# Idle cores kept on, and key/value blocks spread among the query blocks

### What is the reference?

```python
def rms_norm(x, g):
    return x * lax.rsqrt(jnp.mean(x * x, axis=-1, keepdims=True) + EPS) * g

# layer 0
z = rms_norm(h, norm_g[0]) @ w_in_ab[0]            # 4096 -> q 2048, k 256, v 256, gate_a 2048, u 2048, gate_b 2048
y_a = window_attention(q, k, v, rel_bias, sinks) * silu(gate_a)     # 32 heads, 4 key/value heads, window 128
y_b = multiscale_pool(u, w_pool, pool_scale) * silu(gate_b)
h = h + concat([y_a, y_b]) @ w_out_ab[0]
# layer 1
val, glu_gate, gate_c = split(rms_norm(h, norm_g[1]) @ w_in_c[0], 3)
y_c = conformer_conv(val, glu_gate, ...) * silu(gate_c)             # depthwise conv of 31 taps, layer norm
h = h + y_c @ w_out_c[0]
out = rms_norm(h, final_norm_g)[:, 16:]
```

### What does the change do?

Three things change together. Odd cores no longer skip everything: their VectorE clears one partition of the ring buffer (20480 elements) and multiplies it by itself 55 times, each time waiting for the one before. Each key/value chunk now comes right behind the four query chunks that use the same rows of the input, in the stream and on TensorE; the sums of squares move from bank 7 to bank 5, since banks 6 and 7 now hold the key/value sums all through the query unit. ScalarE issues the loads of the matrices, columns and bias once the query chunks up to the twelfth are used, ahead of its square root.

```diff
--- before.py
+++ after.py
@@ -25,6 +25,7 @@
 CORES = 8
 WORKERS = CORES // 2
 NEW = SEQ // WORKERS
+HOLD = 55
 TG = 32
 GROUPS = 3
 OWN = GROUPS * TG
@@ -50,11 +51,13 @@
 
 UNITS = {"q": (1, 32), "kv": (1, 8), "ga": (1, 32), "gb": (1, 32), "u": (1, 32), "pool": (1, 4), "out0": (2, 32),
          "val": (2, 32), "gate": (2, 32), "gc": (2, 32), "out1": (2, 32)}
-STAGES = (("q", 0), ("kv", 0), ("ga", 0), ("gb", 0), ("u", 0), ("out0", 0), ("out0", 1), ("val", 0), ("gate", 0),
+STAGES = (("q", 0), ("ga", 0), ("gb", 0), ("u", 0), ("out0", 0), ("out0", 1), ("val", 0), ("gate", 0),
           ("val", 1), ("gate", 1), ("gc", 0), ("gc", 1), ("out1", 0), ("out1", 1))
 NCH = {name: n for name, (_, n) in UNITS.items()}
 CHUNKS = sum(k * n for k, n in UNITS.values())
 POOL_AFTER = ("out0", 0, 7)
+
+KV_AFTER = {("q", 0, 4 * j + 3): j for j in range(UNITS["kv"][1])}
 
 COLS = {}
 NCOL = 0
@@ -71,6 +74,8 @@
     for name, k in STAGES:
         for j in range(NCH[name]):
             order.append((name, k, j))
+            if (name, k, j) in KV_AFTER:
+                order.append(("kv", 0, KV_AFTER[name, k, j]))
             if (name, k, j) == POOL_AFTER:
                 order.extend(("pool", 0, i) for i in range(NCH["pool"]))
     return order
@@ -270,6 +275,7 @@
         out_ready = [sem(f"out_ready{n}") for n in range(2)]
         out_done = sem("out_stored")
         dve_step = sem("dve_step")
+        held = sem("held")
 
         block = ctx.enter_context(nc.Block())
 
@@ -350,28 +356,29 @@
 
                     pe.wait_ge(ones_set, 3)
                     pe.wait_ge(sq_total, 1)
-                    nc.tensor.matmul(ps[:, 7, 0:KEYS], ones[:, :], sq_all[:, 0:KEYS], start=True, stop=True)
+                    nc.tensor.matmul(ps[:, 5, 0:KEYS], ones[:, :], sq_all[:, 0:KEYS], start=True, stop=True)
                     for g in range(GROUPS):
                         for s in range(STRIPS):
                             at = OWN_AT + TG * g
-                            nc.tensor.matmul(ps[TG * s:TG * s + TG, 7, KEYS + g:KEYS + g + 1], sq_all[:, at:at + TG],
+                            nc.tensor.matmul(ps[TG * s:TG * s + TG, 5, KEYS + g:KEYS + g + 1], sq_all[:, at:at + TG],
                                              ones[:, 0:1], start=True, stop=True)
                     for i in range(2):
                         at = KEYS + GROUPS + i
-                        mm = nc.tensor.matmul(ps[:, 7, at:at + 1], sq_all[:, P * i:P * i + P], ones[:, 0:1],
+                        mm = nc.tensor.matmul(ps[:, 5, at:at + 1], sq_all[:, P * i:P * i + P], ones[:, 0:1],
                                               start=True, stop=True)
                     mm.then_inc(sq_summed, 1)
 
-                def keys_values():
-
-                    def nothing(bank, first):
-                        return nc.tensor.matmul(ps[:, bank, :], ones[:, :], zero[:, :].broadcast_to([P, STRIP]),
-                                                start=first, stop=not first)
-
-                    pe.wait_ge(var_ready, 1)
-                    nothing(6, True)
-                    nothing(7, True)
-                    for j in range(NCH["kv"]):
+                def nothing(bank, first):
+                    return nc.tensor.matmul(ps[:, bank, :], ones[:, :], zero[:, :].broadcast_to([P, STRIP]),
+                                            start=first, stop=not first)
+
+                def keys_values(j):
+
+                    def task():
+                        if j == 0:
+                            pe.wait_ge(ones_set, 3)
+                            nothing(6, True)
+                            nothing(7, True)
                         c = place("kv", 0, j)
                         landed(c)
                         for kk in range(4):
@@ -388,6 +395,7 @@
                             nothing(6, False)
                             mm = nothing(7, False)
                         mm.then_inc(chunks_used, 1)
+                    return task
 
                 def turn(bank, src, done, *waits):
                     def task():
@@ -471,10 +479,10 @@
 
                 every = tuple(range(GROUPS))
                 unit("q", 0, 0, own_x, every, ready={4 * g: (xg_ready, g + 1) for g in range(8)},
-                     hooks={14: [input_sums]})
-                keys_values()
+                     hooks={**{4 * g + 4: [keys_values(g)] for g in range(7)}, 14: [input_sums]})
+                keys_values(7)()
                 pe.wait_ge(mats_in_s, 16)
-                unit("ga", 0, 3, own, every, ready={0: (hn_ready, 4)}, hooks={
+                unit("ga", 0, 3, own, every, free=((var_ready, 1),), ready={0: (hn_ready, 4)}, hooks={
                     2: [turn(6, q[:, 0, :], q_turned, (q_copied, 1), (kT_ready, 1))],
                     3: [turn(7, q[:, 1, :], q_turned, (q_copied, 2), (v_ready, 1))],
                     6: [turn(6, q[:, 2, :], q_turned, (q_copied, 3), (qT_ready, 1))],
@@ -548,7 +556,15 @@
 
         @block.vector
         def _(dve):
-            with dve.If(dve.value_load(works_in, min_val=0, max_val=1) == 1):
+            works = dve.value_load(works_in, min_val=0, max_val=1)
+            with dve.If(works == 0):
+                idle = raw[0:1, :, :]
+                nc.vector.memset(idle, 0.0).then_inc(held, 1)
+                for i in range(HOLD):
+                    dve.wait_ge(held, i + 1)
+                    nc.vector.tensor_tensor(idle, idle, idle, ALU.mult).then_inc(held, 1)
+                dve.wait_ge(held, HOLD + 1)
+            with dve.If(works == 1):
                 steps = 0
 
                 def after(ins):
@@ -648,7 +664,7 @@
                 nc.vector.tensor_reduce(sq_all[:, 0:KEYS], sq_sum.rearrange("p g t -> p t g"), AX.X, ALU.add)\
                     .then_inc(sq_total, 1)
                 dve.wait_ge(sq_summed, 1)
-                variance(ps[:, 7, 0:SUMS], root0)
+                variance(ps[:, 5, 0:SUMS], root0)
                 i = after(inverse_root(1, root0))
                 dve.wait_ge(dve_step, i)
                 nc.vector.tensor_copy(rcol[:, :], root0[:, 2, KEYS:SUMS]).then_inc(rstd0_ready, 1)
@@ -792,12 +808,12 @@
                         act.wait_ge(sq_added, g - 1)
                     nc.scalar.activation(sq[:, g % 2, :, :], xT[:, 4 * g:4 * g + 4, :], ACT.Square)\
                         .then_inc(sq_ready, 1)
-                root(1, root0)
-
-                act.wait_ge(chunks_used, end("q", 0))
+                act.wait_ge(chunks_used, place("q", 0, 12))
                 act.dma_start(mats[:, :, :], mats_in).then_inc(mats_in_s, 16)
                 act.dma_start(cols[:, EARLY:], cols_in[:, EARLY:]).then_inc(cols_in_s, 16)
                 act.dma_start(bias, bias_in).then_inc(bias_in_s, 16)
+                root(1, root0)
+                act.wait_ge(chunks_used, end("q", 0))
                 act.wait_ge(rstd0_ready, 1)
                 for g in range(GROUPS):
                     nc.scalar.activation(q[:, g, :], ps[:, g, :], ACT.Copy, scale=rcol[:, g:g + 1]).then_inc(q_copied, 1)
```

### What did one profiled run look like?

The page is one execution under the profiler, slowest core; times in us unless marked ns, Lnnn a source line. Parts: engine busy times, 40 slices in busy tenths (PEclk is TensorE's granted clock), DMA queues, the critical chain, the costliest instruction groups (busy, mean ns, idle before and its releaser), DMA issues.

```text
span 1323.1 us, 22838 instructions; the slowest of 8 cores (6.9 to 1323.1 us)
## 1 busy us (share of the span) xinstructions
PE 1204.6 (91%) x10998; PEld 407.5 (31%) x10998; DVE 287.3 (22%) x269; ACT 83.2 (6%) x164; POOL 12.0 (1%) x10
## 2 busy tenths in 40 slices
PE   6999899999999987689999999999999879987876
PEld 1337623333333321122223333333333224321211
DVE  3500164433000000000010000079301991200000
ACT  1100011121100100000010000000001000100000
POOL 0000210000000000000000000000000000000000
PEclk9999999999999998889999999999999999999998
DMA  9999479989999995579999999999999999999996
GB/s 370 426 423 395 177 269 359 347 329 357 380 394 403 421 370 192 206 286 371 370 367 376 407 409 407 410 379 417 411 410 405 428 428 427 427 427 426 427 428 276
DMA packets 36092, 494.18 MB, mean 373 GB/s; under 512 B 4128, under 2 KB 4256, under 8 KB 5920
## 3 DMA queue, kind: packets, MB, share of 16 engines
q1 hardware_dynamic: 34848, 486.29, 90.7%
q10 hardware_dynamic: 1152, 6.43, 1.2%
HBM read 491.66 MB, written 1.05 MB: 372 GB/s over the span
## 4 chain that ended last, share of the span: by engine, by line
PE 65%; DMA 33%; SPq 1%; ACT 1%; issue 0%; DVE 0%; ACTq 0%
PE ps L338 59%; DMA raw<-w_stream 33%; PE ps L467 1%; PE ps L381 1%; PE ps L397 1%; PE ps L450 1%; PE ps L385 1%; PE ps L383 1%; PE ps L412 0%; SPq L280 0%; PE ps L422 0%; PE ps L437 0%; PE ps L438 0%; PE ps L423 0%; SPq L286 0%
## 5 line engine op out<-in xcount | busy, mean ns | idle before, releaser
L338 PE MATMUL ps<-raw,own 128*32 128x512 f32 x5632 | 617.8, 594 | 22.8 <-DMA raw<-w_stream 22.8
L338 PE MATMUL ps<-raw,attn 128*32 128x512 f32 x2560 | 304.1, 623 | 67.3 <-DMA raw<-w_stream 66.9
L338 PEld LDWEIGHTS ps<-raw,own 128*32 128x32 f32 x5632 | 183.5, 110 | 429.1 <-issue 394.8
L338 PE MATMUL ps<-raw,work 128*32 128x512 f32 x1536 | 168.5, 599 | 15.6 <-DMA raw<-w_stream 15.6
L338 PEld LDWEIGHTS ps<-raw,attn 128*32 128x32 f32 x2560 | 80.2, 114 | 281.7 <-issue 176.5
L338 PEld LDWEIGHTS ps<-raw,work 128*32 128x32 f32 x1536 | 51.1, 111 | 131.0 <-issue 114.3
L729 DVE TENSOR_TENSOR work<-attn,cols 128x3968 f32<-128x3968 f32 x16 | 68.7, 4292 | 31.3 <-ACT attn L887 30.8
L732 DVE TENSOR_REDUCE attn<-work 128x128 f32<-128x3968 f32 x16 | 68.6, 4286 | 0.5
L720 DVE TENSOR_TENSOR work<-work 128x512 f32<-128x512 f32 x6 | 3.8, 688 | 207.6 <-ACT work L881 207.6
L696 DVE TENSOR_TENSOR work<-ps,work 128x512 f32<-128x512 f32 x6 | 3.8, 684 | 159.5 <-PE ps L338 159.5
L687 DVE TENSOR_TENSOR attn<-ps,attn 128x512 f32<-128x512 f32 x3 | 1.9, 685 | 153.9 <-PE ps L450 153.9
(11 more groups left out here) (116 smaller groups left out, 333.1 us busy)
## 6 DMA issues: line engine op xcount, KB each, us to landing
raw<-w_stream SPq DMA_DIRECT2D x228, 2048.0 KB, 18.5
raw<-w_stream SPq DMA_DIRECT2D x4, 1024.0 KB, 14.7
work<-x_t SPq DMA_DIRECT2D x8, 416.0 KB, 16.7
attn<-bias_in ACTq DMA_DIRECT2D x1, 2496.0 KB, 54.0
work<-rows_in ACTq DMA_DIRECT2D x1, 1536.0 KB, 13.4
cols<-cols_in ACTq DMA_DIRECT2D x1, 1076.0 KB, 33.3
work<-gf_in ACTq DMA_DIRECT2D x1, 512.0 KB, 21.8
out_t<-work SPq DMA_DIRECT2D x2, 256.0 KB, 2.5
```

The costliest lines, as they stand in the source:

```text
L338: mm = nc.tensor.matmul(ps[TG * s:TG * s + TG, bank + i, :], stationary(j, s, g), raw[:, c % RING, STRIP * s:STRIP * s + STRIP], start=j = ...
```

### How long did it take before?

| what | number |
|---|---|
| time, median of 3 runs | 1335.09 us (1330.45 to 1335.99) |
| the profiled execution's own time, and its span | 1325.14 us, 1323.1 us (core 4) |
| spans of cores 0, 2, 4, 6 | 1296.9, 1298.6, 1323.1, 1309.7 us |
| spans of cores 1, 3, 5, 7 | 7.1, 6.9, 7.4, 7.1 us |
| TensorE busy, core 4 | 1204.6 us (91%) |
| weights moved, core 4 | 486.29 MB in queue q1 |

### What was predicted before the run?

Each worker was taken as bound by TensorE (some 2.6 us per 1 MB chunk) or the stream (about 2.5 us). Without spells workers end near 1265 us; minus 5 for the order, plus a few us for timed runs: 1264 us, range 1250 to 1328.

### Faster or slower?

The edit saved 5.5% of the run time.

The changed kernel takes 1260.46 us (median of 4 runs, 1259.32 to 1261.96), the kernel before 1334.96 us on the same chip: a ratio of 0.9449, 95% interval 0.9425 to 0.9473. The profiled execution took 1260.04 us, with a span of 1258.2 us.

What follows compares the result with a forecast made beforehand.

Steps and rivals of the forecast that it cites:

- an aftermath of that early end: Weight stream of all workers: slow spells follow odd cores' end at 6.9 us by some 340 to 470 us.
- its price of 45 us: Core 4's long spell: 100 us at 222 instead of 405 GB/s costs 45 us.
- other starved stretches: Core 4 outside its long spell: about 14 us more lost where TensorE lacks weights.
- The five transfers: Core 4's spell: five transfers stand queued though the DMA engines are only 0.58 busy.
- all four workers have one such spell: Each worker has one slow spell, at different times and so in different stages, hence not the program's doing.
- starved end: End of the key/value stage: table loads compete with the stream there; ending this is part of the 5 us gain.
- The order's 5 us: Start of the kernel: key/value blocks among query blocks let the stream run ahead, and tables stop competing; 5 us gained.
- The last term: Whole kernel: a few us added to the sum, as timed runs stand above the profiled one.
- The rival sum: Spells unrelated to odd cores, tables among query blocks starve TensorE 9 us, front gains nothing: 1344 us; no separate chance given.

### Why the prediction held, and which of its steps did not

**The main cause, as forecast: the odd cores' early end.** The kernel went from 1334.96 to 1260.46 us, nearly all of it because the odd cores no longer end at 7 us. The prediction put the slow spells of the weight stream down to an aftermath of that early end. Shown: with the odd cores kept on and nothing else changed, the kernel took 1264.8 us against 1322.1 us for the kernel before beside it; with the new order and early tables but odd cores off it took 1332.4 us. With cores 1 and 5 on and 3 and 7 off, cores 0 and 4 ended at 1256.8 and 1257.1 us, cores 2 and 6 at 1298.8 and 1330.3 us in one execution. Ending the odd cores at 415 us moved them behind 415 us (the first from about 480 us on, the long ones from about 680 us on). Keeping them on with ScalarE in VectorE's place gave 1261.8 us. How the ended core reaches its neighbour's stream stays open.

**What a spell costs, and its price of 45 us.** The prediction took core 4's spell as 100 us at 222 instead of 405 GB/s, 45 us, another 14 us for other starved stretches, and ended every worker at 1265 us. With the odd cores on and the old order the four workers' spans were 1259.6 to 1262.3 us in the profiled execution, the time 1264.8 us. The sum came out within 6 us, and core 4 by itself gained 60.8 us between the two profiled executions where 59 were forecast. It could, since TensorE or the full stream limits nearly every stretch, and lost bytes are not made up for later. The five transfers that the prediction took as queued in the spell do not stand in the rows that it names; 41.5 us to landing, at one transfer every 10 us, make some four under way at a time, an estimate that bears the reading out.

**Where the spell lies: half right.** The prediction had one spell for each worker, 340 to 470 us behind the end of the odd cores. On cores 0, 4 and 6 there are two disturbances: a short one within some 70 to 220 us behind that end, and the long one of about 100 us, which begins between about 270 and 510 us behind it, by worker and run. Core 2 showed the long one alone in all four profiled executions that disturbed it. The step that "all four workers have one such spell" holds for core 2 only. The forecast survived it for two reasons. On cores 0 and 6 the old order hid most of the first disturbance: it fell mostly on the key/value stage, where a chunk takes TensorE 6.3 us and the stream needs 2.5 us. On core 4 it cost 8.5 us between 140 and 180 us, and the prediction had counted these among its 14 us of other starved stretches, without saying that they were of the same kind.

**The tables do not starve the old stage.** The prediction gave part of its 5 us to tables that compete with the "starved end" of the key/value stage. That step failed. In the kernel before, core 4 was busy 71.53 of the 80 us from 100 to 180 us. With the odd cores on and the tables still loaded behind the queries it was busy all 80, as the other three workers were, and core 6 waited for no weights from 80 to 300 us. The starvation there was the first disturbance.

**The order's 5 us: direction right, size 3.7 us, and only with the odd cores on.** On one chip and with odd cores on, cores 0 and 2 ended at a median of 1257.8 us with the new order and 1261.5 us with the old. In the profiled executions of core 0 the next unit starts at 155.66 against 156.84 us, 1.2 us earlier; over the first 300 us the stream averages 358 against 355 GB/s, which is 0.9 MB more, or an estimated 2.1 us of a stream of 427 GB/s (on cores 2 and 6 it is 360 against 355, an estimated 3.5 us), and it is the stream that limits the end, at 427 GB/s between 1000 and 1200 us. With odd cores off the new order gains nothing: 1332.4 against 1322.1 us, while the first disturbance starves query chunks (21.7 us idle between 100 and 180 us on core 6, against 1.1 us in the kernel before, and 5.2 us just ahead of it).

**The last term missed.** The prediction added a few us because timed runs stood above the profiled one. After the change they do not: 1260.46 us timed, 1260.04 us profiled. The spread went with the spells: the kernel before took 1325.1 to 1336.0 us in five runs, the changed kernel 1259.3 to 1262.0 us. So the time came out 3.5 us under the forecast of 1264 us.

**The rival sum** (the spells have nothing to do with the odd cores, and the tables starve TensorE, 1344 us) falls: keeping the odd cores on took the spells away by itself, and the changed kernel's core 4, with its tables among the query chunks, was busy all 80 us from 100 to 180 us.

### What carries over to other kernels?

Before tuning a stage that shows waits for a stream, lay the same stretch of all cores side by side: a slow spell that comes on each core in a different stage of the same program is hardly made by the code of those stages. Where some cores of a pair have nothing to do, keep their programs alive until shortly before the workers end; a chain of multiplies on VectorE and one of copies on ScalarE both did here, and the end of the chain (here 1210 us) must lie within the workers' time and so late that nothing of the aftermath (from about 70 us behind it) meets them. Judge changes of the order only after such a disturbance is gone: with it, this one measured 0.7% slower, without it 0.3% faster.

### What did the runs show of the hardware?

- A core whose program has ended disturbs the weight stream of the core it is paired with (1 for 0, 3 for 2, 5 for 4, 7 for 6): within some 70 to 220 us behind its end (seen on cores 0, 4 and 6, never on core 2) and again for about 100 us, beginning 270 to 510 us behind it. In the worst 40 us shown, the stream runs at 202 to 210 GB/s instead of 405. Where one die's odd cores stayed on and the other's did not, the two disturbances together cost a worker 43 to 77 us. What traffic it is, the profile does not show: the ended core's own records hold none. Every run here has its cores' spans and clocks on record, so none shows whether the recording or something else that follows a program's end takes part. That stays open.
- In the gaps of a spell 15 of the 16 DMA engines stand idle for 2.5 to 3 us while one is busy (share 0.06 to 0.07, 20 to 22 GB/s).
- The Trainium skill, "HBM Reference", section "Specifications (TRN2)", says that the two cores of a pair share their memory's bandwidth and that a core streaming alone reaches about 425 GB/s. The trace agrees with the second: 426 to 428 GB/s in the last stretches. No run here shows whether the disturbance comes by way of that sharing.
- In core 4's long spell TensorE waits some 3 us ahead of each pair of chunks, and the granted clock is 0.83 on average, between its levels of 1.2 and 2.4 GHz; the pair then takes 7.05 us instead of 5.36. The stream sets the pace there, with a pair's 2 MB every 10 us, so the lower clock costs nothing of its own.
- On one partition, a multiply of 20480 elements took VectorE 21.48 us (1.05 ns each), a clearing 17.1 us, a copy on ScalarE 17.27 us.
